# First modulation weights in column blocks, with the first input-projection passes between the blocks

**Trace summary.** How to read it: one execution, slowest core, us unless ns; L and a number is a source line. 1 busy time by engine, 2 the same in 40 slices (tenths; PEclk the granted TensorE clock), 3 DMA queues, 4 the chain that set the end, 5 groups by cost and what they waited for, 6 DMA issues and landing times.

```text
span 655.9 us, 10980 instructions; the slowest of 8 cores (642.0 to 655.9 us)
## 1 busy us (share of the span) xinstructions
PE 565.8 (86%) x4432; PEld 468.6 (71%) x4432; DVE 404.4 (62%) x668; ACT 228.8 (35%) x381; POOL 256.8 (39%) x188
## 2 busy tenths in 40 slices
PE   1658999699999889898999989998786999899972
PEld 0328888598888669697899989988776765456520
DVE  0547698999933868748998998565539434210001
ACT  0016523522356734443344343332343444311100
POOL 0000867839777208333544544664673300000000
PEclk9857999799999999998999999998998899999997
DMA  8989788467649679899999999989999299999990
GB/s 215 311 250 289 253 229 263 128 197 224 222 139 275 230 217 288 238 260 292 291 278 265 303 279 255 248 256 239 239 253 261 109 292 320 320 303 303 331 316 23
DMA packets 136704, 164.02 MB, mean 250 GB/s; under 512 B 6151, under 2 KB 105294, under 8 KB 136398
## 3 DMA queue, kind: packets, MB, share of 16 engines
q1 hardware_dynamic: 125552, 136.78, 71.1%
q10 hardware_dynamic: 11102, 26.54, 13.6%
HBM read 161.70 MB, written 1.61 MB: 249 GB/s over the span
## 4 chain that ended last, share of the span: by engine, by line
PE 45%; DMA 22%; DVE 15%; POOL 5%; ACT 4%; issue 3%; SPq 3%; ACTq 0%; DVEq 0%; POOLq 0%
PE banks L643 9%; PE banks L601 8%; PE banks L602 7%; PE banks L603 7%; DMA raw<-in_ada_w 6%; DMA raw<-in_ffn_w 6%; POOL w L588 5%; DMA late<-in_ffn_w 3%; DMA out_hgrn<-PX 2%; ACT w L1372 2%; SPq L1325 2%; DVE Kd L2161 2%; DMA vada_raw<-in_ada_w 2%; DVE Qd L2161 2%; PE banks L719 2%
## 5 line engine op out<-in xcount | busy, mean ns | idle before, releaser
L588 POOL TENSOR_TENSOR w<-raw,w 128x512 fp32r<-128x512 f32 x167 | 242.4, 1479 | 261.1 <-ACT w L1372 261.0
L601 PE MATMUL banks<-h_hi,w 128*128 128x256 f32 (+1 forms) x600 | 176.7, 294 | 16.4 <-DVE h_lo L1857 5.4
L602 PE MATMUL banks<-h_lo,w 128*128 128x256 f32 (+1 forms) x600 | 171.9, 287 | 0.0
L603 PE MATMUL banks<-h_hi,w 128*128 128x256 f32 (+1 forms) x600 | 171.8, 286 | 0.0
L1372 ACT ACTIVATE w<-raw 128x2048 fp32r<-128x2048 f32 (+2 forms) x66 | 110.7, 1680 | 76.5 <-PE banks L603 32.6
L601 PEld LDWEIGHTS banks<-h_hi,w 128*128 128x128 f32 (+1 forms) x600 | 116.6, 194 | 25.0 <-issue 12.9
L602 PEld LDWEIGHTS banks<-h_lo,w 128*128 128x128 f32 (+1 forms) x600 | 116.7, 195 | 0.2
L603 PEld LDWEIGHTS banks<-h_hi,w 128*128 128x128 f32 (+1 forms) x600 | 116.5, 194 | 0.2
L588 DVE TENSOR_TENSOR w<-raw,w 128x512 fp32r<-128x512 f32 (+1 forms) x66 | 80.4, 1251 | 34.6 <-ACT w L1372 34.3
L601 PE MATMUL banks<-u_hi,w 128*128 128x256 f32 x176 | 50.9, 289 | 7.2 <-POOL w L588 7.2
L726 PE MATMUL banks<-raw,cond 128*32 128x256 f32 x448 | 35.6, 445 | 23.7 <-DMA raw<-in_ada_w 23.7
(11 more groups left out here) (390 smaller groups left out, 892.3 us busy)
## 6 DMA issues: line engine op xcount, KB each, us to landing
raw<-in_ada_w SPq DMA_DIRECT2D x28, 1024.0 KB, 10.0
raw<-in_ffn_w SPq DMA_DIRECT2D x44, 512.0 KB, 10.9
vada_raw<-in_ada_w ACTq DMA_DIRECT2D x20, 1024.0 KB, 10.9
raw<-in_w_in_even SPq DMA_DIRECT2D x18, 1024.0 KB, 9.6
raw<-in_ffn_w SPq DMA_DIRECT2D x16, 704.0 KB, 12.1
raw<-in_ffn_w SPq DMA_DIRECT2D x9, 1024.0 KB, 18.6
late<-in_ffn_w SPq DMA_DIRECT2D x9, 1024.0 KB, 17.4
part<-in_ffn_w SPq DMA_DIRECT2D x8, 1024.0 KB, 18.4
```

Source lines behind the costliest of these rows:

```text
L588: eng.tensor_tensor(low_part(s)[:, at:to], whole_raw(u, at, to), high(s)[:, at:to].bitcast(F32), ALU.subtract).then_inc(S[done], 1)
L601: pe.matmul(out, s_hi, m_hi, start=first and j == 0, stop=False)
L602: pe.matmul(out, s_hi, m_lo, start=False, stop=False)
L603: mm = pe.matmul(out, s_lo, m_hi, start=False, stop=last and j == len(terms) - 1)
```

**Timings so far.**

- time, median of 2 runs (range): 655.0 us (652.82 to 657.19)
- profiled execution: its time, span of the slowest core: 658.35 us, 655.9 us
- spans of the cores: 642.0 to 655.9 us
- PE busy / DVE / ACT / POOL: 86% / 62% / 35% / 39%
- DMA: 164.02 MB, mean 250 GB/s
- chain that ended last: PE 45%, DMA 22%, DVE 15%, POOL 5%, ACT 4%
- of it, DMA raw<-in_ada_w: 6% of the span

**Task.**

```python
m = jax.nn.silu(cond) @ ada_w + ada_b          # (1024,) @ (1024, 6144)
shift, scale, ... = jnp.split(m, 6)            # the first 2 x 1024 columns
h = rms_norm(x, norm1_g) * (1 + scale) + shift # x: 256 tokens x 1024
p = h @ w_in_even                              # (1024, 4624): q, f_f, f_b, i, g, ...
...                                            # HGRN2 and mLSTM mixers, SwiGLU, layer 1
```

**Patch.** The eight units become four blocks of two: block b holds columns 256 b to 256 b + 255 of shift (first unit) and of scale (second unit), over all 1,024 rows. Their partial sums lie in four groups of partitions and are added by a matmul with a column of ones. After a block its two row tiles of h are normed. Output tiles 0 to 3 are computed as two pairs, one bank each, in parts of two row tiles between the blocks: the strips of a block stand ahead of the passes of the former block. The input x is loaded first. Modulation units 5, 6 and 7 go to three buffers of a region used later ("far").

```diff
+PAIRS = 2
+BLOCKS = ADA_PLACES["start"] // 2
+FIRST_FAR = (("ada0", 5), ("ada0", 6), ("ada0", 7))
-    ada("start", 0, 7)
-    add("in0", 1, DT, 256)
-    ada("start", 7)
-    add("in0", 1, DT, 256, 1)
+    for b, i in enumerate((0, None, 1, None)):
+        add("ada0", 2, DT, 256, 2 * b)
+        if i is not None:
+            add("in0", 1, DT, 256, i)
...
+            elif units[u][:2] in FIRST_FAR:
+                buffer_of.append(RAW + FIRST_FAR.index(units[u][:2]))
...
+            def block_strips(b, between=None):
+                out = adas.fill(pe, ("block", b))
+                for kind in range(2):
+                    if kind and between is not None:
+                        between()
+                    u = number[("ada0", 2 * b + kind)]
+                    pe.wait_ge(raw_in[buffer_of[u]], raw_need[u])
+                    w = loaded(u)
+                    for k in range(2):
+                        for g in range(4):
+                            mm = pe.matmul(out[32 * g:32 * g + 32, 256 * kind:256 * kind + 256], cond[:, 2 * g + k, :],
+                                           w[:, 2 * g + k, :], start=k == 0, stop=k == 1, skip_group_check=True)
...
+            def block_columns(b):
+                adas.was_read(pe, ("block", b))
+                out = adas.fill(pe, ("block_mod", b))
+                for j in range(4):
+                    mm = pe.matmul(out[:, j:j + 1], flat(ada_row)[:, j * P:j * P + P], ones[:, 0:1], start=j == 0, stop=j == 3,
+                                   skip_group_check=True)
+                mm.then_inc(adas.done, 1)
...
+            def pair_features(p, first, end):
...
+                for k in range(first, end):
+                    pe.wait_ge(S["h_ready"], k + 1)
+                    unit_ready(u, k)
+                    for c in range(2):
+                        w1, w2 = weight(u, DT, k, c * P)
+                        out = pair_out[p][:, T * c:T * c + T]
+                        pe.matmul(out, w1, h_hi[:, k, :], start=k == 0 and c == 0, stop=False, skip_group_check=True)
+                        pe.matmul(out, w1, h_lo[:, k, :], start=False, stop=False, skip_group_check=True)
+                        mm = pe.matmul(out, w2, h_hi[:, k, :], start=False, stop=k == DT - 1 and c == 1, skip_group_check=True)
+                if end == DT:
+                    mm.then_inc(dense.done, 1)
+                    release[u] = (dense.done, dense.at[("in0", 2 * p)] + 1)
...
-            modulation("start", 0, 2)
             pe.wait_ge(S["x_in"], 16)
...
-            modulation("start", 2, 6)
...
-            modulation("start", 6)
-            columns_to(2)
+            block_strips(0, small_rows)
+            block_columns(0)
+            for b in range(1, BLOCKS):
+                block_strips(b)
+                pair_features(0, 2 * b - 2, 2 * b)
+                block_columns(b)
+            pair_features(1, 0, DT - 2)
+            for p in range(PAIRS):
+                pair_features(p, DT - 2, DT)
-            first_features([("in0", j) for j in range(2)], [in0(j * P) for j in range(2)], 0)
-            for j in range(2, 12):
+            for j in range(2 * PAIRS, 12):
...
+            sp.dma_start(xtok[:], I["x"].rearrange("(c p) d -> p c d", p=P)).then_inc(S["x_in"], 16)
             sp.wait_ge(S["c_in"], 16)
...
+                elif name == "ada0" and i < 2 * BLOCKS:
+                    at = D * (i % 2) + 256 * (i // 2)
+                    pieces_of = [(dst, k_first(w["ada0"])[:, :, at:at + 256])]
...
-                if n == 0:
-                    split_to(1)
-                    act.wait_ge(S["scaled"], DT)
-                    act.wait_ge(S["shift_ready"], 1)
                 for m in range(DT):
                     if n == 0:
+                        if m % 2 == 0:
+                            act.wait_ge(S["shift_ready"], m // 2 + 1)
                         act.activation(h_hi[:, m, :], x_scaled[:, m, :], ACT.Identity, scale=gain[:, 0, m:m + 1],
                                        bias=mod[:, 0, m:m + 1]).then_inc(S["hhi_ready"], 1)
+                        if m in (1, 5):
+                            split_to(m // 4 + 1)
                         continue
...
+                if j < 2 * PAIRS:
+                    act.activation(dst[:, h:h + 2, :], bk[:, :].rearrange("p (h t) -> p h t", h=2), f)\
+                        .then_inc(dense.read(("in0", j)), 1)
+                    continue
...
+            for b in range(BLOCKS):
+                block_row(b)
+                if b == 0:
+                    dve.wait_ge(S["rstd_ready"], 1)
+                    scale_x(0, 2)
+                first_norm(b)
+                if b == 0:
+                    scale_x(2, DT)
+                if b in (0, 2):
+                    low_share("in0", b // 2)
```

More of the change, by code:

```diff
@@ L178, in vector_share @@
 def vector_share(name, i):
-    return 4 if name == "in0" and i < 2 else 2 if (name == "up0" and i >= 2) or (name == "out0" and i == 3) else 1 if name == "down0" else 0
+    return 4 if name == "in0" and i < PAIRS else 2 if (name == "up0" and i >= 2) or (name == "out0" and i == 3) else 1 if name == "down0" else 0
 NATIVE = ("ada0", "ada1", "uq", "out1", "up1", "down1")
@@ L509, in build @@
                 buffer_of.append(turn_of[(u - first_far) % len(turn_of)])
-        previous = [max((v for v in range(u) if buffer_of[v] == buffer_of[u] and v not in shared_by.get(u, ())), default=None)
+        previous = [max((v for v in range(u) if buffer_of[v] == buffer_of[u] and v not in shared_by.get(u, ())
+                         and units[v][:2] not in FIRST_FAR), default=None)
                     for u in range(len(units))]
@@ L720, in turn @@
                 tr.then_inc(ring.done, 1)
+            def block_strips(b, between=None):
[10 more added lines that the diff above has]
+                                           w[:, 2 * g + k, :], start=k == 0, stop=k == 1, skip_group_check=True)
+                    if kind == 0:
+                        mark(mm, ("block", b))
+                        release[u] = (S["half_used"], marks[("block", b)])
+                mm.then_inc(adas.done, 1)
+                release[u] = (adas.done, adas.at[("block", b)] + 1)
@@ new lines, in block_columns @@
+            def block_columns(b):
[4 more added lines that the diff above has]
+                                   skip_group_check=True)
+                mm.then_inc(adas.done, 1)
+            pair_out = {}
+            def pair_features(p, first, end):
+                u = number[("in0", p)]
+                if first == 0:
+                    pair_out[p] = dense.fill(pe, ("in0", 2 * p))
+                for k in range(first, end):
[10 more added lines that the diff above has]
+                    release[u] = (dense.done, dense.at[("in0", 2 * p)] + 1)
@@ L746, in vada_total @@
                 mm.then_inc(adas.done, 1)
-            columns_made = [0]
+            columns_made = [2]
             def columns_to(end):
@@ L879, in _, with small_rows @@
                 for g in range(2):
-                    turn(dense, ("x", c, g), [(j * P, xtok[:, c, (4 * g + j) * P:(4 * g + j + 1) * P])
-                                              for j in range(4)])
-            modulation("start", 2, 6)
[L883 to L890, removed]
-            modulation("start", 6)
-            columns_to(2)
+                    turn(misc, ("x", c, g), [(j * P, xtok[:, c, (4 * g + j) * P:(4 * g + j + 1) * P])
+                                             for j in range(4)])
+            def small_rows():
+                pe.wait_ge(S["rows_in"], 16 * (len(ROWS) - 1))
+                turn(misc, "vec", [(0, vec_rows[0:NROWS, :])])
+                pe.wait_ge(S["adab_in"], 16)
+                turn(misc, "ada_b", [(0, ada_rows[:, :])])
+                pe.wait_ge(S["small_in"], 48)
+                out = misc.fill(pe, "rowb")
+                pe.matmul(out[:, 0:32], ones[0:1, :], row_in[:, :], start=True, stop=True).then_inc(misc.done, 1)
+                stat(0)
+            block_strips(0, small_rows)
[7 more added lines that the diff above has]
+                pair_features(p, DT - 2, DT)
             in0 = lambda c: (number[("in0", c // 256)], c % 256)
-            first_features([("in0", j) for j in range(2)], [in0(j * P) for j in range(2)], 0)
-            for j in range(2, 12):
+            for j in range(2 * PAIRS, 12):
                 features(("in0", j), *in0(j * P))
@@ L1259, in _ @@
                     sp.dma_start(const_odd[:, :], I["shape_constants"][:, NCONST:NALL]).then_inc(S["odd_in"], 16)
-                if u == 2:
-                    sp.dma_start(xtok[:], I["x"].rearrange("(c p) d -> p c d", p=P)).then_inc(S["x_in"], 16)
                 last = previous[u]
@@ L1482, in _ @@
                 for g in range(2):
-                    dense.was_read(act, ("x", c, g))
+                    misc.was_read(act, ("x", c, g))
             act.preload_act_table_set("natural_log_exp_and_others")
@@ L1496, in _ @@
```

(41 more changed lines are left out.)

**Forecast.** The prediction took the first stage as DMA-bound: last block at about 44 us, pair 0 done at about 56 instead of 60.5, remainders 5 us earlier, most of that kept to the end, giving 650.5 us, range 645.5 to 656.

**After the run.** The kernel now needs 0.79% more time.

The kernel became slower. The median is 661.9 us after the change and 657.0 us before it; the ratio is 1.0079 with a 95% interval of 1.0054 to 1.0104, where 0.993 was forecast. Ratios and means over runs are of fast runs alone, as in some runs of either kernel the cores of a die show a lower clock and take longer. The profiled execution took 659.95 us, and the span of its slowest core was 658.1 us.

The account below looks back on a forecast made before the run.

Parts of the forecast that it names:

- 11.9 MB at some 300 GB/s put the last block at about 44 us: First stage's loads: about 11.9 MB at some 300 GB/s, read from the profile's windows, land the last modulation block at about 44 us.
- One more megabyte ahead of the last block: DMA order in the first stage: input unit 1, 1 MB, is fetched ahead of the last block, which lands at about 44 us.
- Pair 0 ends 12 us behind the landing, as only 72 passes are left.: TensorE, first stage: 72 of 96 passes remain, 60 needed before pair 0 ends at about 56 us, before about 60.5.
- the 5 us of the forecast: Start of the next stage: GpSimd's remainders of input unit 2 start at about 59 us, 5 us earlier.
- The table load of ScalarE gets out of the way.: ScalarE before the split of input unit 2: a table load that delayed it about 1 us now lies ahead of the release.
- What the first stage wins or loses comes through to the end.: Stages after the first: their pace is untouched and DMA has spare share, so most of the 5 us reaches the end.
- The strongest other way: Rival, first stage: 1 KB runs cost about 4 us, strips delay passes; pair 0 ends at 61 us or later, time about 657.

**Why the prediction was wrong, step by step.**

The forecast was 650.5 us, a gain of 0.7%; the measured ratio of the times is 1.0079 (interval 1.0054 to 1.0104).

The main cause of the loss is the late landing of the last modulation block. The change makes the first projection passes depend on blocks, but the next stage (the split of input unit 2 and all behind it) still waits for the last block. That one landed at 50.9 us in the mean of the cores, where the eighth unit had landed at 45.0 us. With half of the last two blocks' bytes left out, and all else as changed, it landed at 41.7 us, the split came at 56.9 us in place of 63.0 us, and the kernel took 0.9947 of the time before (interval 0.9918 to 0.9977).

- *The step that failed: "11.9 MB at some 300 GB/s put the last block at about 44 us".* It landed at 50.9 us. Two terms were mis-sized. First the rate, which was read from windows with most bytes in packets of 4 KB; the column blocks come in packets of 1 KB, and the cores moved 269 GB/s from 20 to 45 us, where they had moved 306. Packets of 1 KB alone, put into the kernel before, brought 283 GB/s; the same loads in the same number of issues with 4 KB packets brought 306, on a chip that is up to 2% faster. On that chip the column blocks with half of the last bytes left out moved 282. The packets do not explain all of it: from 10 to 30 us the changed kernel moved 265 GB/s and the kernel before with column blocks alone 289, against 307; what else of the change slows the loads stays open. Second the bytes: on the slowest core 207, 273, 269 and 292 GB/s over 10 us each and 272 for 9.6 us are 13.0 MB by 49.6 us, 1.1 MB more than the 11.9 MB of the forecast (of which 11.5 MB are the eleven loads of 1 MB). Units behind the last block share the queues while it lands. At 300 GB/s the 1.1 MB are 3.7 us. The kernel before did the same, and its trace would have told it: 160, 298, 308 and 275 GB/s over 10 us each and 300 for 6.7 us are 12.4 MB by 46.7 us, where the eight units, one input unit and the input x are 10.5 MB. And the 46.7 us that the forecast was set against is the latest of the eight cores; their mean is 45.0 us.
- *One more megabyte ahead of the last block* was known, and its price was not set against the kernel before, where input unit 1 came last. With the unit put behind the last block (and pair 0 ahead of pair 1) the landing was 46.72 us, against 50.15 us with the order alone: 3.4 us. That is more than half of the 5.9 us by which the landing came later than before. For the rest the lower rate is the likely cause: column blocks alone, in the order of the kernel before, moved the landing by 1.7 us.
- *Pair 0 ends 12 us behind the landing, as only 72 passes are left.* In the changed kernel the size held: 49.6 to 60.7 us on the slowest core. In the mean of the cores there are 12.1 us from the landing to the split, 15.5 us before: 3.4 us are won, and the late landing takes 5.9 us. But the passes are not all that sets it. With pair 0 finished ahead of all of pair 1, 36 passes less stood in its way, and the split came only 1.4 us nearer to the landing (10.7 us). And with half of the last two blocks' bytes left out, where the landing was 2.3 us earlier than forecast, the split came 15.2 us behind it: VectorE's remainder of input unit 1 held up the partial sums of the last block, a wait that the prediction put at nothing. So a landing at 44 us would not have given the 5 us of the forecast either; even at 41.7 us the split was 3.6 us earlier than before. Against the kernel before with two issues per unit, on the same chip, the landing was 2.8 us earlier and the split 3.0 us, so the new order itself won next to nothing there.
- *The table load of ScalarE gets out of the way.* It did: the timeline has it at 58.03 us, ahead of the pair's evacuation at 60.84 us; before, it ended at 61.6 us, when the bank was full already.
- *What the first stage wins or loses comes through to the end.* It did for most: 3.0 us at the split were 2.7 us at the end in the run with half of the last two blocks' bytes left out, against a kernel as fast as before on the same chip.
- *The strongest other way*, 1 KB runs that transfer 10% slower and strips ahead of ready passes, was named with 657 us, outside the range. Its first part came, with a rate 12% lower from 20 to 45 us. But its loss of 2 us is less than half of the measured 5.2 us, the unit fetched ahead, which cost more, is not in it, and no run tests the strips.

Some of the loss is not placed. The mean split is 2.5 us late, the latest core's 3.1 us, and the time 5.2 us. Two kernels whose mean split was that of the kernel before within 0.3 us, one with small packets alone and one with input unit 1 last and pair 0 first, still took 1.0077 and 1.0051 of the time. In the trace with small packets alone the core whose eighth unit landed last (49.3 us, 4 us behind the mean) also ended last; in the trace of the changed kernel the slowest core, 658.1 us, had the earliest landing, 49.6 us. So about half of the 5.2 us is the late start of the second stage, and where the other half arises stays open. In one of the two kernels part of it is spread between the cores: with input unit 1 last and pair 0 first the slowest core ended 3.5 us later than before over the runs, the mean of the cores 1.5 us. With small packets alone it is 4.4 and 4.0 us. That the small packets bring it is not shown: the kernel with the same loads in 4 KB packets has 0.9998, but the one with half of the last two blocks' bytes left out has small packets too, and its time has no such excess over its split.

**What to carry to other kernels.**

When a stage waits for its last transfer, cutting it into blocks that can be used earlier helps only if the last block lands no later: keep the packet size where you can, and put nothing ahead of the last block that is not needed before it. Sum the bytes up to a landing from a trace, units behind it included, and take the rate from a stretch with the same packets. When a wait is reordered, look at the next wait for the same resource: finishing one pair first delayed the other by nearly as much (2.2 and 1.9 us). And ask which wait takes over once a landing does come earlier: here it was the remainder of another unit on the same VectorE.

**What the runs showed of the hardware.**

Eight cores at once moved 306 GB/s each with 4 KB packets among those of 1 KB and 283 GB/s with 1 KB packets for the same rows, with a DMA share of 0.98 in both; the kernel with 1 KB packets and its twin with 4 KB ran on different chips, which can make up to 2% of the difference. The Trainium skill, "DMA: Bandwidth & Descriptors", section "Why small descriptors are slow (HBM only)", gives a fixed cost of about three cycles per packet beside 32 bytes per cycle; an estimate by that page is 140 cycles for 4 KB in four packets against 131 in one, a rate 6% lower. The trace agrees in direction and shows 7.5% with the chips' difference in it, although part of the packets before were of 1 KB already. That each small packet is slow by itself is not shown: in the kernel before, from 20 to 45 us, the 1 KB packets among the others went at 319 GB/s by their own times on 16 engines, and the 4 KB packets at 309.

The strips of one unit took 3.64 us at a granted clock of 1.00 when all wrote one group of 32 output partitions (the timeline of the kernel with the column blocks of the loads alone, below), and 1.00 us when they went round the four groups at the same clock (the chain of the kernel after has such a row at 72.30 us).

```profile
32.00 3.64 PE L770 MATMUL banks<-raw,cond 128*32 128x256 f32 x16 [0.92 <-DMA raw<-in_ada_w]
```
The Trainium skill, "TensorEngine Tiling (Array Packing)", section "Theoretical Speedup", names up to four times for tiles of at most 32; the trace shows 3.6 times here.
